# Two places where TensorE's products change their order: around the first attention scores, and between the attention and x transposes

## The edit

The time-step projection moves between the second and the third value product. The scores of head 0 move between the third and the fourth. ScalarE's queue follows: the third value copy stands behind the exponential of the softplus, the fourth behind head 0's exponentials. Behind the attention transposes the first z half comes at once (its banks 0 and 1 are free when the gates have been copied), then the wait for the attention copies, the first four x transposes, the second z half, the other four, the third z half, and only then the first C-times-B product.

```diff
-                def half(c, u, m):
+                def half(c, u, m, emptied=None):
 
                     if u == 0:
                         chunk_wait(c)
-                    wait(bank_empty, m - 1, L)
+                    wait(bank_empty, m - 1 if emptied is None else emptied, L)
...
-                for c in range(2):
-                    chunk_wait(C_V + c)
+                def values(c, b):
+
+                    if b == 0:
+                        chunk_wait(C_V + c)
...
+                values(0, 0)
+                values(0, 1)
                 pe.wait_ge(wdt_loaded, 16)
                 for b in range(TB):
                     for k in range(KD):
                         ins = pe.matmul(bank[3][:, b * 2 * SH:(b + 1) * 2 * SH], hT[:, k, b * P:(b + 1) * P],
                                         wdt_all[:, L, k * 2 * SH:(k + 1) * 2 * SH], start=(k == 0), stop=(k == KD - 1))
                 ins.then_inc(dt_proj.sem, 1)
-
+                values(1, 0)
...
                 scores(0)
+                values(1, 1)
                 half(C_XBC, 0, M_XBC)
...
-                wait(bank_empty, M_ATT + 4, L)
...
-                wait(xbc_ready, NXBC // 2, L)
-                for i in range(4):
-                    turn_x(i)
-                half(C_Z[0], 0, M_Z)
-                for i in range(4, 8):
-                    turn_x(i)
-                half(C_Z[0], 1, M_Z + 1)
-                wait(xt_empty, 8, L)
-                c_times_b(0)
...
+                half(C_Z[0], 0, M_Z, M_ATT)
+                wait(bank_empty, M_ATT + 4, L)
+                wait(xbc_ready, NXBC // 2, L)
+                for i in range(4):
+                    turn_x(i)
+                half(C_Z[0], 1, M_Z + 1)
+                for i in range(4, 8):
+                    turn_x(i)
                 beside("z", 2)
+                wait(xt_empty, 8, L)
+                c_times_b(0)
                 for g in range(GROUPS):
...
-                for i in range(4):
+                def values(i):
                     c, b = divmod(i, 2)
                     wait(bank_full, M_V + i + 1, L)
                     act.activation(v_tok[:, b, c * 512:(c + 1) * 512], bank[i % 2][:], ACT.Copy).then_inc(bank_empty.sem, 1)
+
+                values(0)
+                values(1)
                 wait(lam_in, 1, L)
                 act.activation(lam2[:], lam2[:], ACT.Exp).then_inc(lam_exp.sem, 1)
...
                 act.activation(sp[:, 1, :], sp[:, 1, :], ACT.Exp, scale=-1.0).then_inc(dt_act.sem, 1)
+                values(2)
...
                 exps(0)
+                values(3)
                 raw(0)
```

More of the change, by code:

```diff
@@ L476, in _ @@
                     half(C_QK + c, 1, M_QK + 2 * c + 1)
-                for c in range(2):
-                    chunk_wait(C_V + c)
+                def values(c, b):
+                    if b == 0:
+                        chunk_wait(C_V + c)
                     w = w_ring[:, ring_slot(C_V + c), :].rearrange("p (k n) -> p k n", k=KD)
[L481 to L489, removed]
+                    m = M_V + 2 * c + b
+                    wait(bank_empty, m - 1, L)
+                    for k in range(KD):
+                        ins = pe.matmul(bank[m % 2][:], hT[:, k, b * P:(b + 1) * P], w[:, k, :],
+                                        start=(k == 0), stop=(k == KD - 1))
+                        if b == 0 and k == 0:
+                            ins.then_inc(chunk_freed.sem, 1)
+                    ins.then_inc(bank_full.sem, 1)
+                values(0, 0)
+                values(0, 1)
                 pe.wait_ge(wdt_loaded, 16)
```

## What the kernel has to compute

```python
h = rmsnorm(x, norm1_g[l])
proj = h @ w_in[l]
q, k, v, z, xbc, dt_raw, gate_logits = jnp.split(proj, SPLIT_POINTS, axis=-1)
q = partial_rotary(q...); k = partial_rotary(k...)
att = rmsnorm(diff_attention(q, k, v, lam), subln_g[l]) * (1.0 - lam_init)   # 8 heads, 2 maps each
a_out = att.reshape(b, s, V_COLS) @ w_att_br[l]
# mamba2_bidir
xbc = jax.nn.silu(centred_dwconv(xbc, conv_w, conv_b))
xs, bm, cm = jnp.split(xbc, ...)
dt = jax.nn.softplus(dt_raw + dt_bias)
cb = jnp.einsum('bclgn,bcsgn->bgcls', cc, bc)                                # "C times B"
y_diag = jnp.einsum('bgrcls,bcsgrp->bclgrp', cb[:, :, None] * decay_in, xs)
m = rmsnorm(y * jax.nn.silu(z), norm_g)
x = x + (g_att * a_out + g_ssm * (m @ w_ssm_br[l])) @ w_out[l]
x = x + peer_ffn(rmsnorm(x, norm2_g[l]), ...)
```

## Where the time went without the edit

| what | us |
|---|---|
| median of 3 runs | 2300.86 (2300.37 to 2301.25) |
| the profiled execution's own time; its span | 2301.66; 2299.8 |
| TensorE busy in the span | 2027.7 (88%) |
| chain of waits: four value products (L485) | from 73.66, 27.47 |
| chain of waits: time-step projection (L494) | from 101.13, 3.53 |
| chain of waits: VectorE and ScalarE without a TensorE piece | from 104.68 to 117.15 |
| chain of waits: one half of a chunk (L464) | 6.91 to 7.10 |
| ScalarE's four attention copies (L874), timeline | from 269.37, 2.42 |
| TensorE's waits from 1130 to 1560 (layer 1): L507 for L826, L568 for L874, L524 for L1207, L507 for L1147 | 1.8, 1.2, 0.9, 0.5 |
| idle before those four in layer 0, timeline | 1.78, 1.21, 0.90, 0.47 |

### Profiler output for the unedited kernel

How to read it: one execution, slowest core, us unless ns; L and a number is a source line. 1 busy time by engine, 2 the same in 40 slices (tenths; PEclk the granted TensorE clock), 3 DMA queues, 4 the chain that set the end, 5 groups by cost and what they waited for, 6 DMA issues and landing times.

```text
span 2299.8 us, 22471 instructions
## 1 busy us (share of the span) xinstructions
PE 2027.7 (88%) x7952; PEld 1293.4 (56%) x7952; DVE 1338.5 (58%) x3200; ACT 757.5 (33%) x2039; POOL 571.0 (25%) x598
## 2 busy tenths in 40 slices
PE   7999999999988877777799999999999888777776
PEld 6688888865444423222386888888654444222222
DVE  2277457247776676664424764761576765766644
ACT  2143265023333233323311443550233333233233
POOL 1000002014433333333210000020244343333332
PEclk9999999999999999999999999999999999999999
DMA  5423354749999999999843334536699999999997
GB/s 197 151 110 140 146 201 175 283 197 421 421 421 421 421 421 421 421 421 420 356 172 114 141 116 175 202 143 277 271 421 421 421 421 421 421 421 421 421 421 293
DMA packets 91440, 706.25 MB, mean 307 GB/s; under 512 B 10784, under 2 KB 10912, under 8 KB 16832
## 3 DMA queue, kind: packets, MB, share of 16 engines
q0 software_dynamic: 79424, 554.87, 58.6%
q1 hardware_dynamic: 11184, 146.29, 16.6%
q10 hardware_dynamic: 720, 3.67, 0.4%
HBM read 702.56 MB, written 1.18 MB: 306 GB/s over the span
## 4 chain that ended last, share of the span: by engine, by line
PE 55%; DMA 30%; DVE 8%; ACT 4%; issue 2%; POOL 2%; DVEq 0%; ACTq 0%; POOLq 0%
PE bank L464 24%; DMA ring_a<-in_peer_uv,ex_i 18%; PE bank L740 12%; DMA ring_c<-in_peer_uv,ex_i 6%; PE bank L449 5%; DVE ring_a L1539 3%; DMA ring_f<-in_peer_uv,ex_i 3%; DMA ring_d<-in_peer_uv,ex_i 3%; PE bank L604 2%; PE bank L690 2%; PE bank L656 2%; PE bank L485 2%; ACT diag L1005 1%; PE bank L636 1%; POOL ring_a L1674 1%
## 5 line engine op out<-in xcount | busy, mean ns | idle before, releaser
L464 PE MATMUL bank<-hT,w_ring 128*128 128x256 f32 x2560 | 568.5, 382 | 1.9 <-ACT hT L784 1.9
L464 PEld LDWEIGHTS bank<-hT,w_ring 128*128 128x128 f32 x2560 | 485.6, 191 | 73.8 <-issue 6.4
L993 ACT ACTIVATE gel<-act_u 128x2 f32<-128x2 f32 x260 | 52.8, 203 | 804.9 <-DVE ring_d L1539 169.0
L740 PE MATMUL bank<-ring_d,diag 128*128 128x512 f32 x416 | 196.0, 615 | 46.2 <-ACT diag L1005 46.2
L740 PE MATMUL bank<-ring_a,diag 128*128 128x512 f32 x416 | 192.8, 607 | 49.0 <-ACT diag L1005 49.0
L740 PE MATMUL bank<-ring_c,diag 128*128 128x512 f32 x400 | 185.9, 608 | 52.2 <-ACT diag L1005 51.9
L740 PE MATMUL bank<-w_ring,diag 128*128 128x512 f32 x416 | 191.0, 602 | 44.2 <-ACT diag L1005 44.2
L740 PE MATMUL bank<-ring_f,diag 128*128 128x512 f32 x400 | 185.4, 607 | 39.8 <-ACT diag L1005 39.3
L1674 POOL DMA_INDIRECT ring_a<-in_peer_uv,ex_i x104 | 103.6, 996 | 328.7 <-DVE ex_i L1477 182.4
L1005 ACT ACTIVATE diag<-cst,wgt 128x128 f32<-128x128 f32 x512 | 178.0, 394 | 8.5
L1539 DVE SCALAR_TENSOR_TENSOR ring_a<-ring_a,h 128x1024 f32<-128x1024 f32 x104 | 123.2, 1222 | 89.0 <-DMA ring_a<-in_peer_uv,ex_i 88.8
(11 more groups left out here) (263 smaller groups left out, 2630.9 us busy)
## 6 DMA issues: line engine op xcount, KB each, us to landing
w_ring<-in_w_stream SPq DMA_DIRECT2D x60, 2048.0 KB, 7.6
fbuf<-cs_rows_dram POOLq DMA_DIRECT2D x32, 512.0 KB, 5.3
wq<-in_w_stream SPq DMA_DIRECT2D x6, 2048.0 KB, 12.5
out<-in_w_stream SPq DMA_DIRECT2D x2, 2048.0 KB, 15.8
keys<-in_keys_t ACTq DMA_DIRECT2D x2, 1024.0 KB, 4.8
ring_a<-in_peer_uv,ex_i POOLq DMA_INDIRECT x104, 13.9
w_ring<-in_peer_uv,ex_i POOLq DMA_INDIRECT x104, 13.8
ring_d<-in_peer_uv,ex_i POOLq DMA_INDIRECT x104, 13.7
```

Of the source, the lines that this page charges most:

```text
L464: ins = pe.matmul(two(m % 2)[:, j % 2, :], w[:, k, j * P:(j + 1) * P], hT[:, k, :], start=(k == 0), stop=(k == KD - 1))
L740: ins = pe.matmul(bank[b0 + n][:], diag[:, PAIR * (m % 2) + s, :], ring[m % RING_PAIRS][:, s, DM + n * 512:DM + (n + 1) * 512], start=(k = ...
L993: act.activation(gel[:, b, c0:c1], act_u[:, b, c0:c1], ACT.Gelu).then_inc(gelu_done.sem, 1)
```

## On the chip

The edit hardly moved the run time (-0.43%).

| | before | after |
|---|---|---|
| median us | 2300.55 | 2290.98 |
| ratio after/before, 95% interval | | 0.9957 [0.9947, 0.9967] |
| the profiled execution's own time; its span | 2301.66; 2299.8 | 2292.80; 2291.0 |
| TensorE busy in the span | 2027.7 (88%) | 2028.0 (89%) |

The change is faster by 0.43%. One of the six executions after the change was slow (2328.74 us at a granted clock of 0.95, against 0.991 to 0.993); the median in the table counts it, the ratio does not, and the five others have a median of 2290.52 us.

What follows compares the result with a forecast made beforehand. TensorE was taken to set the pace where the change acts. Four closed gaps of 4.36 us a layer, 8.7 us over two layers, gave 2300.9 - 8.7 = 2292.2 us, range 2290.8 to 2294.8.

Steps and rivals of the forecast that it cites:

- four idle gaps of TensorE: TensorE's waits per layer: 0.5 us for VectorE's projection read, 1.8 for head 0's exponentials, 0.9 its weights, 1.2 attention copies.
- the line from the time-step projection over softplus, maxima and exponentials to head 0's weights: Ends 12.5 us after the projection; some 22 us of TensorE work would hide it, so the first three gaps go.
- the later C-times-B product would cost nothing: Behind a third z half: 9.7 us needed before the output product, 21.5 there, 14.6 remain; no new wait.
- The slower time of 2306.0 us: C-times-B's 6.9 us delay reaches the output product in both layers: 13.8 lost against 8.7 won; slower chance 0.02.
- all behind it moves forward whole: What follows the reordered products, gathers included, is released by them and should move forward whole; no separate size given.
- The sum of the gaps, 4.36 us a layer: TensorE's unrounded idle times 0.47 + 1.78 + 0.90 + 1.21, in both layers 8.7 us, all to be won.
- The range, 2290.8 to 2294.8: Whole kernel's time around a likeliest 2292.2 us; faster 0.90, within 0.2% 0.08, slower 0.02.
- the base: The kernel's time before the change, taken as 2300.9 us, from which the 8.7 us were subtracted.

## Review

### Why the prediction was right in its mechanism and too small in size

**What the time came from.** The change closed four idle gaps of TensorE in each layer and opened none. Measured from the first value product to the projection of the state-space branch, a layer took 337.05 or 337.06 us before and 332.31 or 332.32 after, in both layers and in a second trace of the change: 4.74 us a layer, 9.5 us in all, against 9.9 us (7.6 to 12.2) by the timed runs. With the second place put back as before, the distance was 333.73, so the first place (projection and scores) is worth 3.32 us a layer and the second (z half and C-times-B) 1.42.

**That the line from the time-step projection over softplus, maxima and exponentials to head 0's weights would hide behind two value products, the scores and a half: right.** The weights were ready at 104.7 us and needed at 114.1. What the prediction didn't tell apart is which move does it: with the scores put back behind the fourth value product and only the projection early, the distance was 332.31 us, the same as with both moves, and the weights still came 2.5 us early. The earlier projection is enough for the whole 3.32 us; from the scores' move there was nothing left to win.

**That the later C-times-B product would cost nothing: right.** The estimate was a masked matrix ready near 299 and an output product near 310.5 us; they came at 296.9 and 307.2, as the estimate left out that the first place moves everything some 3 us forward. The slower time of 2306.0 us, in which the delay of C-times-B reaches the output product, did not occur: 10 us were to spare. The move is needed: with C-times-B back ahead of the third z half, TensorE waited 1.3 us a layer for the x copies, and the distance was 333.84, as long as with the second place undone.

**That all behind it moves forward whole: right.** From the state-space projection to the last addition of the experts, layer 0 took 738.76 us before (410.71 to 1149.47) and 738.46 after (406.18 to 1144.64).

**The sum of the gaps, 4.36 us a layer: the step that failed.** It measured 4.74, so 8.7 us of forecast stand against 9.5. The prediction priced each gap at its idle time in front of an instruction and put at nothing what else a gap costs: in a running stream TensorE starts a product before the one ahead of it has ended, and behind a gap it can't. The timeline before, around the three gaps of the first place:

```profile
105.12 1.14 PE L507 MATMUL bank<-qk 64*128 64x256 f32 x8 [0.47 <-DVE sp L1147]
...
115.15 1.14 PE L507 MATMUL bank<-qk 64*128 64x256 f32 x8 [1.78 <-ACT e_buf L826]
117.19 0.66 PE L524 MATMUL bank<-cst,e_buf 128*128 128x128 f32 x4 [0.90 <-DVE e_buf L1207]
```

and after, where the same products follow a half without a gap:

```profile
106.01 7.07 PE L464 MATMUL bank<-hT,w_ring 128*128 128x256 f32 x32
113.01 1.14 PE L510 MATMUL bank<-qk 64*128 64x256 f32 x8
114.08 0.66 PE L528 MATMUL bank<-cst,e_buf 128*128 128x128 f32 x4
```

The products last as long as before (1.14 and 0.66 us), but the scores now start 0.07 us before the half ends (113.01 against 113.08; the first scores likewise at 97.97 against 98.04), and the transposes 0.07 before the scores end. So each of the three gaps cost 0.07 more than its idle time; the reordered value products and half take 0.05 more in the chain (34.62 against 34.57) and the projection 0.01 less, which leaves 3.15 + 0.21 - 0.04 = 3.32. At the second place sixteen x transposes took 1.97 us of the chain behind the gap and 1.75 behind a running half: 0.16 of it is lost overlap, 0.06 a longer run, and 1.42 was measured against 1.21. The ends of products are modelled in the profile, so the split is approximate; the distances need no such ends.

This term is half of the miss. The timed runs put the time at 2290.7 us, 1.5 under the forecast of 2292.2: some 0.8 is the sum of the gaps (9.47 against 8.72), 0.3 the base (2300.86 us from three executions, 2300.55 from six), and the last 0.4 is inside the interval of the ratio, 2.3 us on either side. With the right sum the forecast would have been 2291.4.

**The range, 2290.8 to 2294.8: too tight below.** It left 1.4 us under the forecast; the three executions of before lay within 0.9 us. With an interval of 2.3 us on either side, a result 0.1 us outside the range is partly chance. Thirteen later executions of before spread from 2298.76 to 2305.27, six of them up to 2299.43 and six from 2300.14 to 2301.54; nine on another chip, from 2298.84 to 2306.28, show no such two groups. A difference of 2.3 us can arise ahead of the change: the first query and key halves took 57.81 us in the trace of before, 57.94 and 57.65 in two traces of the change and 55.52 in three of its variants, with the same code up to there. In the long ones 6 or 7 products went into 2 us until about 21 us, in the short ones 11, as in layer 1 at a granted clock of 0.50 and of 1.00. That points to the clock, but the granted clock reads 1.00 in both kinds of start, so the cause is not shown. With 22 transposes on TensorE ahead of its first work the start was short, and five times of the change on the other chip lay within 1.4 us at a median of 2289.28. That the transposes did this is not shown, since three traces had the short start without them. That the two groups of times of before are these two starts is a guess: only the profiled execution of a kernel leaves a trace.

**Why the two profiled spans differ by 8.8 and not by 9.5 us.** Beside the 9.47 us of the two layers, the execution after began its value products 0.20 us later, took 0.20 longer from the last addition of the experts to layer 1's first query product (6.96 against 6.76) and 0.76 longer for layer 1's query and key halves (58.41 against 57.65), and won 0.30 and 0.24 in the two stretches from the state-space projection to the last addition: 9.47 - 0.20 - 0.20 - 0.76 + 0.30 + 0.24 = 8.85. The 0.76 goes with the clock. Behind the 4.0 us in which TensorE waits for layer 1's norm the granted clock was 0.50, until about 1157.5 us after the change, 5.9 us into the stretch, against some 4.3 us before. With transposes filling that gap, and others at the start, the clock stayed at 1.00 and the stretch took 55.52 us.

### What to carry to other kernels

Where one engine is busy almost without a gap, add up its idle rows around the change, then look how far the first product behind each gap overlaps its forerunner where there is no gap: closing the gap wins both, here 4.74 us a layer for 4.36 of idle time. Before moving two things to close one gap, follow the released line to its end and see if the first move already hides it; here the projection alone did, while at the other place the early z half without the later C-times-B product only shifted the wait to the next copy. And take the spread of the range from where executions of the same code can differ (here 2.3 us at the start alone), not from three times that happen to agree.

### What the runs showed of the hardware

TensorE's clock cost time between the layers. There the engine stood idle for 4.0 us; the granted clock fell to 0.50, the 1.2 GHz level, and the following products ran 6 or 7 in 2 us; at 1.00, the 2.4 GHz level, 11 did. Filling that gap with 32 transposes kept the clock at 1.00 and shortened the stretch from 57.09 to 55.52 us; the median fell from 2289.28 to 2286.87. The Trainium skill, "TensorE: Matmul & The Clock Gate", section "What's actually happening", has it that "the default state is throttled, and activity releases the throttle"; the traces agree, with 0.50 behind the gap and 1.00 with the gap filled. The same section of the Trainium skill says that the number of slow products at a kernel's start varies from run to run of one kernel; the traces agree, with 55.52 and 57.65 to 57.94 us for the same 256 products in kernels with the same code up to there.

The column of the granted clock does not show the slow start of layer 0: it reads 1.00 where 6 or 7 products went into 2 us. The count of products in a stretch is that of the rows at 0.50 in layer 1, which suggests the lower level there and does not prove it.
